# Gelu and gate product of an expert stage: two slots at a time in place of four

## What was changed

Gelu runs after every second dot, on two columns. The gate product is done for two columns, after the first dot of the next pair; VectorE's own slot (the last of four) follows every second product. The diagonals are made at the planned step of the product (two, then one), where before all three came one step after it. TensorE adds rows 0 and 1 of four at planned step 3 of these four and row 2 at step 5; before it was rows 0 and 1 at step 5 and row 2 at step 6. Ring, gathers and sizes of the other tiles stay.

```diff
             def weights(q):
-                n, k = divmod(4 * q, SLOTS)
+                n, k = divmod(2 * q, SLOTS)
                 dve.wait_ge(s_gel, q + 1)
...
-                tt(wgt[:, k:k + 4], gel[:, k:k + 4], gt[:, k:k + 4], ALU.mult).then_inc(s_wgt, 1)
-                s = 4 * q + DS
+                tt(wgt[:, k:k + 2], gel[:, k:k + 2], gt[:, k:k + 2], ALU.mult).then_inc(s_wgt, 1)
+                if q % 2 == 0:
+                    return
+                s = 2 * q + 1
...
-                if q:
-                    dve.wait_ge(s_vdve, q)
-                stt(out=xo, in0=ring[:, s % RING, D:2 * D], scalar=wgt[:, k + DS:k + DS + 1], in1=xo,
+                if q > 1:
+                    dve.wait_ge(s_vdve, q // 2)
+                stt(out=xo, in0=ring[:, s % RING, D:2 * D], scalar=wgt[:, k + 1:k + 2], in1=xo,
...
-                    if s % 4 == 0 and 0 < s <= TOTAL:
-                        weights(s // 4 - 1)
+                    if s % 2 == 0 and 0 < s <= TOTAL:
+                        weights(s // 2 - 1)
...
-                    if s % 4 == 3 and s < TOTAL:
+                    if s % 2 == 1 and s < TOTAL:
                         tables(GEL)
                         act.wait_ge(s_dot, s + 1)
-                        if s // 4 >= 16:
-                            act.wait_ge(s_wgt, s // 4 - 15)
-                        act.activation(gel[:, k - 3:k + 1], dots[:, k - 3:k + 1], ACT.Gelu).then_inc(s_gel, 1)
-                    if s % 4 == 1 and 1 < s <= TOTAL + 1:
-                        q = s // 4 - 1
-                        c0 = 4 * q % SLOTS
+                        if s // 2 >= 32:
+                            act.wait_ge(s_wgt, s // 2 - 31)
+                        act.activation(gel[:, k - 1:k + 1], dots[:, k - 1:k + 1], ACT.Gelu).then_inc(s_gel, 1)
+                    if s % 2 == 0 and 2 <= s <= TOTAL:
+                        q = s // 2 - 1
+                        c0 = 2 * q % SLOTS
                         act.wait_ge(s_wgt, q + 1)
-                        for j in range(3):
-                            r = 3 * q + j
+                        for j in range(2 - q % 2):
+                            r = pe_rank(2 * q + j)
...
             def back():
-                for s in range(4, TOTAL + 3):
+                for s in range(3, TOTAL + 3):
                     yield step_time(s)
-                    q = s // 4 - 1
-                    if s % 4 == 1:
-                        add_row(4 * q)
-                        add_row(4 * q + 1)
-                    if s % 4 == 2:
-                        add_row(4 * q + 2)
+                    if s % 4 == 3:
+                        add_row(s - 3)
+                        add_row(s - 2)
+                    if s % 4 == 1 and s > 3:
+                        add_row(s - 3)
```

## The program it belongs to

```python
def block(args):
    hx, ex, gx = args                 # 128 tokens, expert ids, gates
    ue = u[ex]
    act = jax.nn.gelu(jnp.einsum('btd,bthkd->bthk', hx, ue), approximate=False)
    ve = v[ex]
    return jnp.einsum('bthk,bthkd->btd', gx * act, ve)
```

## Where the time went without the edit

| | before |
|---|---|
| time, median of 3 runs | 3771.11 us (3760.96 to 3772.7) |
| profiled execution | 3770.22 us, span 3768.4 us |
| TensorE matmul | 3079.2 us busy (82%) |
| VectorE | 2541.8 us (67%) |
| ScalarE | 1058.6 us (28%) |
| GpSimd | 1223.4 us (32%) |
| DMA | 1282.43 MB, 340 GB/s over the span |
| mean granted TensorE clock | 0.904 of full |
| chain of waits, by engine | TensorE 60%, VectorE 16%, DMA 11%, issue 6%, ScalarE 6% |

### Profiler output for the unedited kernel

One profiled execution on the slowest core, in us unless ns is written; L12 is line 12 of the kernel. 1 busy time (PEld: TensorE's weight loads), 2 busy tenths in 40 slices (PEclk: granted clock), 3 DMA queues, 4 the chain that ended last, 5 costly groups with the idle time before them and its releaser, 6 DMA issues.

```text
span 3768.4 us, 33881 instructions
## 1 busy us (share of the span) xinstructions
PE 3079.2 (82%) x11216; PEld 1944.1 (52%) x11216; DVE 2541.8 (67%) x5477; ACT 1058.6 (28%) x2116; POOL 1223.4 (32%) x1039
## 2 busy tenths in 40 slices
PE   8587688689896989969887898969899698985766
PEld 7454465456463755636454564637556374552222
DVE  2565554676758767687667767587666876679665
ACT  2131232222522324222331224223242223422111
POOL 0132112123433334233343334323343233433443
PEclk9798899889998999989899899989999798997888
DMA  5498767498998999989998989979898898888998
GB/s 237 197 408 331 272 252 285 161 392 340 379 373 319 371 359 337 349 323 385 359 389 334 365 346 415 377 313 366 355 356 341 321 387 327 335 340 331 421 418 345
DMA packets 181036, 1282.43 MB, mean 340 GB/s; under 512 B 21120, under 2 KB 21376, under 8 KB 27904
## 3 DMA queue, kind: packets, MB, share of 16 engines
q0 software_dynamic: 147456, 1073.81, 72.3%
q1 hardware_dynamic: 31104, 198.07, 13.3%
q10 hardware_dynamic: 2304, 8.39, 0.5%
HBM read 1271.80 MB, written 8.39 MB: 340 GB/s over the span
## 4 chain that ended last, share of the span: by engine, by line
PE 60%; DVE 16%; DMA 11%; issue 6%; ACT 6%; POOL 1%; ACTq 0%; DVEq 0%; POOLq 0%
PE acc L1161 26%; DMA ring<-in_peer,idx 10%; PE pD L937 8%; PE pA L1126 6%; PE pA L1103 6%; DVE ring L660 4%; PE pC L937 3%; PE pD L944 3%; ACT L680 2%; PE pC L944 1%; DVE ar L611 1%; PE pB L1139 1%; PE pA L1055 1%; DVE ar L526 1%; ACT ar L809 1%
## 5 line engine op out<-in xcount | busy, mean ns | idle before, releaser
L362 POOL DMA_INDIRECT ring<-in_peer,idx x1024 | 1221.0, 1192 | 2518.7 <-PE acc L1161 2144.3
L1161 PE MATMUL acc<-ring,diag 128*128 128x512 f32 x3072 | 1562.4, 658 | 420.7 <-ACT diag L897 384.2
L660 DVE CUSTOM_DVE_ANT_0 ring<-ring,H 128x1024 f32<-128x1024 f32 x1024 | 1232.0, 1222 | 321.8 <-DMA ring<-in_peer,idx 312.7
L1161 PEld LDWEIGHTS acc<-ring,diag 128*128 128x128 f32 x3072 | 629.2, 211 | 1170.1 <-issue 675.3
L888 ACT ACTIVATE gel<-dots 128x4 f32<-128x4 f32 x256 | 52.5, 205 | 1291.5 <-DVE dots L660 1290.4
L680 ACT ACT_TABLE_LOAD x296 | 379.8, 1283 | 13.2 <-POOL maskn L350 3.2
L937 PE MATMUL pD<-hTx,wst 128*128 128x256 f32 (+1 forms) x1536 | 355.4, 389 | 30.0 <-ACT kT L716 19.3
L937 PEld LDWEIGHTS pD<-hTx,wst 128*128 128x128 f32 x1536 | 294.9, 203 | 102.6 <-issue 26.5
L897 ACT ACTIVATE diag<-ident,wgt 128x128 f32<-128x128 f32 x768 | 251.2, 392 | 312.9 <-DVE wgt L628 312.6
L635 DVE SCALAR_TENSOR_TENSOR XB<-ring,wgt,XB 128x1024 f32<-128x1024 f32 x256 | 329.0, 1285 | 9.1
L1126 PE MATMUL pA<-hTx,wst 128*128 128x256 f32 (+1 forms) x1024 | 215.3, 366 | 0.0
(11 more groups left out here) (186 smaller groups left out, 2671.3 us busy)
## 6 DMA issues: line engine op xcount, KB each, us to landing
wst<-in_w_all SPq DMA_DIRECT2D x152, 1024.0 KB, 8.9
ring<-in_w_all SPq DMA_DIRECT2D x19, 1024.0 KB, 14.6
ring<-in_peer,idx POOLq DMA_INDIRECT x1024, 9.3
ar<-in_x SPq DMA_DIRECT2D x8, 512.0 KB, 3.6
XB<-in_x SPq DMA_DIRECT2D x8, 512.0 KB, 7.9
stream<-XB ACTq DMA_DIRECT2D x8, 512.0 KB, 5.8
ar<-stream SPq DMA_DIRECT2D x8, 512.0 KB, 3.6
XB<-stream SPq DMA_DIRECT2D x8, 512.0 KB, 9.1
```

The costliest lines, as they stand in the source:

```text
L362: pool.indirect_dma_start(ring[:, s % RING, :], None, peer[:, :], bass.IndirectOffsetOnAxis(idx[:, n % 4, k:k + 1], 0)).then_inc(s_land[s ...
L660: dve.tensor_tensor_reduce(u, u, H[:, n % 3, :], 1.0, 0.0, ALU.mult, ALU.add, dots[:, k:k + 1]).then_inc(s_dot, 1)
L1161: mm = pe.matmul(acc[:, j * 512:(j + 1) * 512], diag[:, r % RD, :], ring[:, s % RING, D + j * 512:D + (j + 1) * 512], start=(k == 0), stop ...
```

## A guess before measuring

The prediction put 26% of the chain of waits on row matmuls and 10% on gathers, with TensorE, 82% busy, capping the gain. It summed 3771 - 55 + 14 = 3730 us and predicted 3735 us, range 3675 to 3795.

## On the chip

Change in run time: +3.2%.

| | before | after |
|---|---|---|
| time, median of 6 runs | 3771.9 us | 3893.33 us (3883.47 to 3901.03) |
| profiled execution | 3770.22 us, span 3768.4 us | 3893.94 us, span 3892.2 us |
| ratio | 1 | 1.0322, 95% interval 1.0302 to 1.0342 |
| TensorE busy; idle (span less busy) | 3079.2; 689 us | 3096.8; 795 us |
| VectorE, ScalarE busy | 2541.8, 1058.6 us | 2558.0, 1175.1 us |

The change made the kernel slower by 3.2%, 121 us. TensorE's busy time grew little, by 17.6 us; its idle time grew by 106 us.

What follows compares the result with a forecast made beforehand.

Steps and rivals of the forecast that it cites:

- the gain of 55 us from the ring: At the ten-slot ring: rows freed sooner cover late gathers, cutting VectorE's 312.7 us wait and the chain's 10%; gain 55 us.
- The product and Gelu terms: On VectorE 256 more products, about 7 us of the end; on ScalarE 256 more Gelus and 50 table loads, about 7.
- The rival: TensorE meets ScalarE's diagonals twice per four slots; its 384.2 us wait grows by a third; 3810 or 3900 us; chance 0.24.

## Afterwards

### Why the prediction was wrong

The prediction was 3735 us (3675 to 3795); the kernel took 3893.33 us.

**The main cause of the loss.** An item is 128 tokens with 64 slots, and a row is the weighted row of one slot that TensorE adds to its accumulator. TensorE's first row of each item was moved to planned step 3, ahead of VectorE's addition of the last item's accumulator at step 4, which must come before it. The wait for that addition grew from 33.2 us (10 times) to 126.0 us (15 times), 8.87 us at a typical start against 2.92 us before. The projection matmuls that had filled this time stood behind the rows and started 14 us later against VectorE's dots. Moving the addition to step 2, one number in the changed kernel, brought it from 3.2% slower to 0.4% slower (3787.29 us against 3775.69 us for the kernel before in the same session). Putting TensorE's first rows of an item back behind the addition brought it to 1.2% slower (3811.23 us). In the old kernel, moving the addition behind the first row cost 1.8% (3833.37 us) by itself, though part of that may be ScalarE's, which waits for the same addition (12.0 us before, 42.2 us then).

**The rest of the loss.** With all of TensorE's rows at their old steps and the pairs kept, the time was 3764.04 us, ratio 0.9989 (0.997 to 1.0008). So the other moved rows, two steps and one step ahead, cost the rest: 47 us measured from the kernel with only the first rows put back, 23 us measured from the one with the addition moved ahead. Why they cost it stays open. TensorE waited 390.5 us for diagonals with only the first rows put back and 193.0 us with all of them, but its idle time as a whole fell by only 14 us (721 to 707), as other waits grew; the other 45 us between these two profiled executions were TensorE's busy time for the same matmuls (3089.5 against 3044.0 us).

**The failed steps.** The larger one is a term put at nothing: the prediction counted the moved rows in planned steps and never asked what the first row of an item waits for. That wait and the work held up behind it made most of the loss: 106 us of it came back (3893.33 to 3787.29 us) when only the addition was moved ahead.

The other is the gain of 55 us from the ring. The prediction said that rows freed two steps and one step sooner would cover late gathers; the 55 us were an estimate without working. Half of the mechanism is there: VectorE's wait for gathers fell from 312.7 to 210.0 us. The end did not get it. Among the kernels in pairs, the one with rows at the old steps has VectorE waiting 277.4 us for gathers and takes 3764.04 us; the one with early rows and the addition moved ahead of them waits 216.2 us and takes 3787.29 us: 61 us less waiting for gathers went with 23 us more time. Nor was a ring buffer free sooner at an item start. At the start of item 6 the gather that waited for the first rows started 12.3 us after the start of the item's fourth dot (1726.01 to 1738.29 us); before it was 10.5 us (1668.12 to 1678.61 us).

**The product and Gelu terms (14 us in all).** VectorE's products went from 256 at 159 ns, 40.7 us, to 512 at 156 ns, 79.8 us: 39 us more, 41 forecast. The Gelus went from 52.5 to 103.6 us, 51 us more as forecast, and the table loads from 296 to 331, 45 us more where 64 had been put. The work was sized well; the 14 us that it was to add to the end was not tested alone. The kernel with the pairs and TensorE's old order took as long as the kernel before (0.9989), but it also makes the diagonals one step sooner, and TensorE's wait for them fell from 384.2 to 193.0 us, so a cost and a gain may cancel there.

**The rival.** The prediction's slower side said that TensorE meets ScalarE's diagonals at two points and that this wait grows by a third, 3810 us or 3900 us at worst. The time landed near that worst case, but not by that wait: it was 384.2 us before and 388.5 us after (118 and 167 times). What grew was the wait for VectorE's addition, which the prediction did not name. A part of the rival is left: with the pairs kept and TensorE's rows at their old steps this wait was 193.0 us, and the early rows outside the item starts cost 23 to 47 us, though it is not shown that they cost it by this wait.

**What was missed in reading.** The diff itself holds the fault: TensorE's row 0 goes from step 5 to step 3, and the addition that it waits for stays at step 4 in the function right above. The wait stood in the profile before with 33.2 us, and it grew to 94.6 us when the addition alone was moved behind the row in the old kernel. So the planned order had kept it small.

**Where a wait costs nothing.** The largest waits for the addition, 13.7 and 9.8 us, came at the starts of items 14 and 15, and those items lost nothing: the dots' lag behind the kernel before was 127 us at the start of item 14 and 127 us at the end of item 15. No projections run beside them, and the DMA engines are busy all the time there (share 1.00). The stretch of item 14 in the kernel after, then in the one before (length of the stretch; busy us and instructions of TensorE's matmuls, its weight loads, VectorE, ScalarE and GpSimd; granted TensorE clock, DMA share, GB/s):

```profile
3560.00:3720.00 160.00, 103.86 (x186) 40.71 (x187) 115.76 (x225) 30.35 (x87) 71.94 (x62) 0.83 1.00 413
```

```profile
3433.00:3593.00 160.00, 106.66 (x187) 42.05 (x185) 114.38 (x210) 25.12 (x70) 71.93 (x63) 0.82 1.00 410
```

### What to carry to other kernels

When one engine's instructions are moved ahead in a hand-made order, list every semaphore that they wait for, also the one that counts only once per block, and check that each release still stands ahead of its waiter in the planned order. An engine that works in order holds up all the ready work behind an instruction that was planned too early. Here buffers that were to be free sooner brought nothing, as the engine that frees them stood still first. To find such a fault, look in the waits for a row whose time has multiplied while its releaser's own work has not, then move the releaser by one step and measure.

### What the runs showed of the hardware

In these traces TensorE's matmuls run in the order of its program. At the start of item 6, 16 projection matmuls had their inputs at 1726.09 us and their weights since 1710.80 us. They started at 1740.49 us, behind eight row matmuls that waited for VectorE until 1734.24 us. The Trainium skill ("PSUM — Partial Sum Buffer", section "Engine vs sequencer instructions") says that a weight load may overlap matmuls in flight, but that matmuls start and complete in program order; this trace agrees.

The clock at this place, in the columns named above, first in the kernel after:

```profile
1719.60:1722.60 3.00, 0.00 (x0) 0.00 (x0) 1.90 (x4) 2.05 (x5) 2.40 (x2) 1.00 1.02 426
1722.70:1725.30 2.60, 1.90 (x8) 1.57 (x8) 0.69 (x1) 2.51 (x4) 0.00 (x0) 0.50 1.01 419
1725.00:1734.00 9.00, 0.36 (x2) 0.00 (x0) 8.77 (x25) 0.83 (x3) 0.00 (x0) 0.50 0.60 249
1734.00:1740.00 6.00, 5.76 (x7) 2.49 (x8) 5.93 (x19) 0.90 (x3) 0.94 (x1) 0.52 0.19 76
1740.00:1746.00 6.00, 6.00 (x24) 4.30 (x23) 5.86 (x14) 0.20 (x1) 1.87 (x1) 1.00 0.97 315
```

And before, at the same place:

```profile
1668.00:1674.00 6.00, 5.17 (x16) 4.02 (x16) 5.93 (x23) 0.32 (x2) 0.00 (x0) 0.73 1.01 421
1674.00:1677.00 3.00, 0.65 (x2) 0.41 (x3) 3.00 (x3) 0.87 (x3) 0.00 (x0) 1.00 0.72 300
1677.00:1682.00 5.00, 5.00 (x14) 2.34 (x13) 4.93 (x17) 0.00 (x0) 1.87 (x2) 1.00 0.62 200
```

In the kernel after, the clock had fallen to its lower level, 1.2 GHz, ahead of the long wait, behind a stretch without matmuls (0.00 us busy from 1719.60 to 1722.60 us). It stayed there through the wait, and the first eight row matmuls (two rows, four records in the profile for each) took 6.42 us. Before, it was at its lower level during part of the projection, whose 16 matmuls took 5.17 us against 3.62 us later; by the first row it was at the upper level, 2.4 GHz, and twelve row matmuls took 5.42 us, 0.45 us each against 0.80. The Trainium skill ("TensorE: Matmul & The Clock Gate", section "What's actually happening") has these two levels, with the lower one after idle time; the trace agrees with 0.50 and 1.00. For eight row matmuls that is 8 x 0.35 = 2.8 us more, and the projection took 5.17 - 3.62 = 1.6 us less, so the clock cost some 1.2 us net in these two groups, an estimate from these rows. Over the whole span TensorE's busy time, in which a lower clock would show, grew by 17.6 us of the 121 us, and the mean granted clock hardly moved (0.904 before, 0.906 after): the clock is at most a small part of the loss.
